# Three seams of an encoder-layer kernel: what is loaded ahead of a fence, when the attention keys are loaded, and where the last normalised tile of the attention is finished

## The chip, the cores and the metric

One Trainium2 chip, all 8 of its cores, one launch. Every core runs the same program on its own share of the batch and exchanges nothing with the others. The metric is the device time of the slowest core in microseconds. The kernel before takes 2602.86 us as the median of three runs (2597.04 to 2604.36).

## The reference

One layer of a streaming encoder, for a prompt group (8 sequences of 2048 rows) and a sample group (32 sequences of 32 rows behind a cache of 2048 keys). In short:

```
mod = silu(c) @ w_cond + b_cond            # nine groups of 1024: shift, scale, gate, three times
x = LN(ALPHA*x + 0.5*(1+g1)*SwiGLU1(x*(1+sc1) + sh1))
h = x*(1+sc2) + sh2
z = h @ w_in                               # retention q,k,v,gate | attention q,k,v | indexer q,k,weights
o_ret = head_norm(retention(rq, rk, rv)) * silu(rg)
o_att = attention over the 256 keys that the indexer scores highest
x = LN(ALPHA*x + (1+g2)*(concat(o_ret, o_att) @ w_out))
x = LN(ALPHA*x + 0.5*(1+g3)*SwiGLU2(x*(1+sc3) + sh3))
```

It returns x of both groups, the new keys, values and indexer keys, and the retention states.

## The kernel before, in words

A core holds one prompt sequence and four sample sequences: 17 tiles of 128 rows, numbers 0 to 15 the prompt, number 16 the four samples. Four stages follow each other, and between two of them stands `fence`: every engine waits, one semaphore after the other, until every semaphore of the stage has its last value; only then does it start its program of the next stage. PE multiplies, DVE and ACT read its results out of PSUM, POOL (GpSimd) does small work and issues the loads that cast float32 to bf16, SP issues the other DMAs. The order of each engine's work is a list that the program writes out (`ffn_order`, `second_order`, `third_order`), and each engine walks it in that order and stops at each wait.

**First feed-forward** (`ffn_stage(c, 1)`). The modulation, then up and gate products over two blocks of rows (9 tiles, 8 tiles), each followed by the down products, one step `("d", i)` per tile. POOL feeds the weights through a ring of six slots. Per tile the normalised rows go to DRAM as bf16 (`c.NS`) and the rows with gain and bias as float32 (`c.XS`).

**Second stage** (`second_stage`). Per tile: PE transposes the normalised rows (`NBI`), DVE applies the input columns `XG` and `XH` (layer-norm gain and bias folded into scale and shift, three small instructions, lines 1033 to 1036, after a wait for the last of five constant loads, `b_cn` 4), PE multiplies by nine groups of `w_in`, and DVE, POOL and ACT do rotary, retention and layout. SP's program starts with `NBI` and the rotary table `TAB` of tile 0 (256 and 512 KB), five constants, the four retention states `S0` of the samples (256 KB each), then `NBI` and `TAB` of tile 1. POOL's program starts with four weight groups and three cache pieces, then waits for `S0` (`b_s0` 3), casts it (line 1126), and only then does the rotary sums `QKb` (lines 1134, 1135), which PE transposes in step `("rt", 0)` (line 886), between the fifth and the sixth product group of tile 0.

**Third stage** (`third_stage`). It works in rounds over `TILES = [1, 3, 5, ..., 15, 16, 14, ..., 2, 0]`: in round r the indexer scores (`X`) of the tile of rank r, bisection for the threshold (`bk`) of ranks r-1 and r-2, attention (`Q`, `V`) of rank r-3. After a tile's last attention unit come `F`, `T` and `W`: divide, transpose, output product and layer norm. POOL works out the norm's constants and, one tile late, multiplies by gain and adds bias (`affine`); ACT normalises; SP stores (`store`) both forms. Queries and head weights of rank r+2 are loaded by `iload` at the end of the scores of rank r (step `Xe`); those of ranks 0 and 1 come earlier. POOL makes the diagonals of the head weights (`diag`, line 1745) when they have landed. SP's program starts with the keys and values of all 17 tiles, two DMAs each:

```
for t in range(NT):
    e.dma_start(out=KT[:, t, :, :]..., in_=c.ATS[t][:, 512:1024])
    e.wait_ge(*at("c_one", 0))
    e.dma_start(out=V[:, t, :, 0:64], in_=c.VTS[t]...)      # 128 rows, 8 runs of 128 bytes each
```

After tile 3 it loads gate rows, gain and bias of the norm (seven DMAs), after tile 16 the first indexer keys of the cache (`ikload`, eight DMAs); then it walks the list. PE waits for keys in groups of four tiles.

**Second feed-forward** (`ffn_stage(c, 2)`). As the first, without the modulation. SP loads the nine input tiles of the first block from `c.NS2`, then the gain and bias columns `LC`, gain, bias and gate rows; DVE needs `LC` for its input columns (line 499), with which DVE and ACT evict the transposed tiles (lines 492, 495, 434). Tiles go in the order 0 to 16.

## Time and profile before

| | |
|---|---|
| median of three runs | 2602.86 us |
| the profiled execution, its time | 2611.38 us |
| its span, slowest core (core 2) | 2610.1 us; the other cores 2584.1 to 2598.5 us |
| busy, share of the span | PE 77%, PEld 38%, DVE 38%, ACT 36%, POOL 35% |
| chain that ended last | PE 51%, issue 11%, POOL 10%, DVE 9%, DMA 8%, ACT 6%, SP's queue 4% |

How to read it: PE is the engine that is busy most, but its busy share sums four stages. The page cuts the span in 40 slices of 65 us; PE is busy nine tenths or more in the feed-forwards and one tenth in the slices where the second stage hands over to the third (1044 to 1109 us) and the third to the second feed-forward (2023 to 2088 us); the slice where the first feed-forward ends (587 to 652 us) has four tenths. The fences stand there. The third stage between them is a chain over all engines.

### The profile page before, as it was taken

What the parts mean: (1) busy time and instruction counts of PE and PEld (TensorE: products, weight loads), DVE (VectorE), ACT (ScalarE), POOL (GpSimd) and SP (SyncE); (2) the same over time, 40 slices, a digit from 0 to 9 for tenths busy, and PEclk for the clock granted to TensorE, in tenths of its full rate; (3) what the DMA queues carried; (4) which work ended last, traced back from release to release, by engine and by line L of the source; (5) the groups of instructions that cost most, each with busy time, mean ns of one, the idle gap of its engine ahead of it and who ended that gap; (6) DMA issues with size and microseconds to landing.
All of it is one profiled execution on the core that took longest, in us unless ns stands there. A gap on an engine that the chain in (4) does not pass through costs nothing.

```text
span 2610.1 us, 41658 instructions; the slowest of 8 cores (2584.1 to 2610.1 us)
## 1 busy us (share of the span) xinstructions
PE 1999.1 (77%) x12864; PEld 996.8 (38%) x13091; DVE 994.0 (38%) x1856; ACT 928.2 (36%) x1571; POOL 903.0 (35%) x1498
## 2 busy tenths in 40 slices
PE   1999999874788888136777787878745199999997
PEld 1545444432344444002233334533322045544443
DVE  0212431122344444237666664155432132253224
ACT  1221421111244444136666664366543031141111
POOL 1001441124355566235543333134452201053015
PEclk9999999987899999556667666576656599999998
DMA  9577558774777785721011025701011547534402
GB/s 168 95 116 117 123 117 145 115 170 128 164 184 171 180 175 115 149 54 34 27 35 43 29 58 117 143 31 37 27 45 61 132 90 124 101 117 98 80 17 97
DMA packets 215076, 262.91 MB, mean 101 GB/s; under 512 B 119871, under 2 KB 148292, under 8 KB 213582
## 3 DMA queue, kind: packets, MB, share of 16 engines
q0 software_dynamic: 54896, 112.75, 27.9%
q1 hardware_dynamic: 159966, 147.48, 19.0%
q8 instruction: 112, 1.84, 0.3%
q14 instruction: 102, 0.84, 0.1%
HBM read 302.65 MB, written 76.56 MB: 145 GB/s over the span
## 4 chain that ended last, share of the span: by engine, by line
PE 51%; issue 11%; POOL 10%; DVE 9%; DMA 8%; ACT 6%; SPq 4%; DVEq 0%; POOLq 0%; ACTq 0%
PE p_pA L611 12%; PE p_pB L617 12%; PE p_pY L663 7%; PE p_Gb L878 6%; PE p_P L1583 3%; DMA s_XR<-xin 2%; PE p_P L1521 2%; DMA s_BIG<-w_condP 2%; PE p_P L1519 2%; POOL s_XO L370 1%; PE p_Yc L1459 1%; ACT s_E L1609 1%; ACT s_JA L1602 1%; POOL s_Tc L1801 1%; POOL s_T L368 1%
## 5 line engine op out<-in xcount | busy, mean ns | idle before, releaser
L611 PE MATMUL p_pA<-s_BIG 128*128 128x512 bf16 (+1 forms) x1710 | 360.2, 351 | 21.7 <-ACT s_S L457 7.5
L617 PE MATMUL p_pB<-s_BIG 128*128 128x512 bf16 (+1 forms) x1732 | 358.8, 348 | 1.5
L663 PE MATMUL p_pY<-s_WD,s_H 128*128 128x512 bf16 x1464 | 325.6, 381 | 19.8 <-DVE s_T L540 14.8
L526 DVE TENSOR_TENSOR s_H<-s_S,p_pB 128x512 bf16<-128x512 f32 (+1 forms) x220 | 133.4, 608 | 532.9 <-PE p_pB L617 523.0
L457 ACT ACTIVATE s_S<-p_pA 128x512 f32<-128x512 f32 (+1 forms) x220 | 117.2, 534 | 524.0 <-PE p_pA L611 524.0
L1679 DVE TENSOR_SCALAR_CACHE_REDUCE s_JD<-s_I,s_BS 128x256 bf16<-128x256 f32 (+14 forms) x270 | 235.9, 874 | 167.4 <-POOL s_BS L1773 157.9
L1602 ACT ACTIVATE s_JA<-s_I,s_BS 128x256 bf16<-128x256 f32 (+14 forms) x270 | 222.1, 822 | 160.4 <-POOL s_BS L1773 92.2
L1609 ACT ACTIVATE s_E<-p_P 128x1024 bf16<-128x1024 f32 x153 | 155.8, 1018 | 234.8 <-PE p_P L1521 161.9
L611 PEld LDWEIGHTS p_pA<-s_BIG 128*128 128x128 bf16 x1760 | 158.7, 99 | 184.9 <-issue 28.8
L617 PEld LDWEIGHTS p_pB<-s_BIG 128*128 128x128 bf16 x1760 | 160.1, 98 | 168.8 <-issue 4.9
L663 PEld LDWEIGHTS p_pY<-s_WD,s_H 128*128 128x128 bf16 x1496 | 145.7, 98 | 193.3 <-issue 23.2
L1519 PE MATMUL p_P<-s_NB,s_M 128*128 128x512 bf16 x241 | 126.8, 526 | 91.0 <-DVE s_M L1693 31.6
L1766 POOL TENSOR_SCALAR s_BS<-s_BS 128x1 f32<-128x1 f32 x270 | 74.1, 274 | 305.7 <-ACT s_JA L1602 196.2
L1478 PE MATMUL p_P<-s_IKT,s_iqT 64*128 64x512 bf16 (+3 forms) x320 | 93.4, 489 | 112.8 <-DMA s_IWc<-iw_scratch 43.5
L878 PE MATMUL p_Gb<-s_BIG,s_XMb 128*128 128x512 bf16 x655 | 160.0, 384 | 25.1 <-DVE s_XMb L1049 23.1
L1521 PE MATMUL p_P<-s_qT,s_KT 64*128 64x128 bf16 x1096 | 143.5, 271 | 22.4 <-ACT s_R L1595 6.9
L1459 PE MATMUL p_Yc<-s_R,s_DIAG 128*128 128x512 bf16 (+4 forms) x326 | 127.8, 488 | 30.6 <-DVE s_I L1738 14.0
L466 ACT ACTIVATE s_T<-s_T,s_mv 128x1024 f32<-128x1024 f32 x34 | 42.2, 1241 | 238.4 <-DVE s_mv L560 238.4
L355 POOL DMA_DIRECT2D s_BIG<-f2gu x44 | 23.7, 541 | 289.8 <-PE p_pB L617 284.2
L1521 PEld LDWEIGHTS p_P<-s_qT,s_KT 64*128 64x128 bf16 x1096 | 81.0, 115 | 111.7 <-issue 111.7
L1646 DVE TENSOR_SCALAR s_R<-p_P 128x1024 bf16<-128x1024 f32 (+4 forms) x90 | 95.1, 1056 | 71.6 <-PE p_P L1478 67.2
L1773 POOL TENSOR_SCALAR s_BS<-s_BS,s_HK 128x1 f32<-128x1 f32 x270 | 104.1, 386 | 48.2 <-POOL s_BS L1768 45.0
(199 smaller groups left out, 2773.2 us busy)
## 6 DMA issues: line engine op xcount, KB each, us to landing
s_BIG<-f1gu POOLq DMA_DIRECT2D x44, 512.0 KB, 8.4
s_BIG<-f2gu POOLq DMA_DIRECT2D x44, 512.0 KB, 6.1
s_BIG<-w_condP POOLq DMA_DIRECT2D x36, 512.0 KB, 10.5
ct_scratch<-s_PO SPq DMA_DIRECT2D x40, 256.0 KB, 3.5
s_XR<-xin SPq DMA_DIRECT2D x17, 512.0 KB, 8.3
xs_scratch<-s_XO SPq DMA_DIRECT2D x17, 512.0 KB, 3.9
s_TAB<-k_rtab SPq DMA_DIRECT2D x17, 512.0 KB, 6.9
s_XRc<-xs_scratch SPq DMA_DIRECT2D x17, 512.0 KB, 4.0
```

Of the source, the lines that this page charges most:

```text
L457: e.activation(out=S[m % 2][:, 0:sn], in_=pA[m % 2][:, 0:sn], func=AF.Silu).then_inc(*hit(s + "_s", m))
L526: e.tensor_tensor(out=H[:, st[2], s0:s0 + sn], in0=S[m % 2][:, 0:sn], in1=pB[m % 2][:, 0:sn], op=ALU.mult).then_inc(*hit(s + "_h", m))
L611: ins = e.matmul(pA[m % 2][:, 0:sn], lhsT=w[:, 0, kc, :], rhs=xmT[:, kc, s0:s0 + sn], start=(kc == 0), stop=(kc == 7))
L617: ins = e.matmul(pB[m % 2][:, 0:sn], lhsT=w[:, 1, kc, :], rhs=xmT[:, kc, s0:s0 + sn], start=(kc == 0), stop=(kc == 7))
L663: ins = e.matmul(pY[half][:, :], lhsT=H[:, f, l0:l0 + 128], rhs=WD[:, f, half * 512:(half + 1) * 512], start=(f == 0), stop=(f == NFC - 1))
L878: ins = e.matmul(G[m % 3][:, 0:n], lhsT=XM[t % 2][:, kc, :], rhs=WI[g][:, kc, :], start=(kc == 0), stop=(kc == 7))
L1459: ins = e.matmul(Y[:, 0:n], lhsT=DIAG[rank[t] % 2][:, 2 * i + par, :], rhs=R[x % 3][:, par, 0:n], start=(i == 0 and par == 0), stop=(i == ...
L1519: e.matmul(bank[:, par, :], lhsT=mask, rhs=NB4[:].rearrange("p a b -> p (a b)"), start=True, stop=True)
L1521: ins = e.matmul(bank[:, par, i * 128:(i + 1) * 128], lhsT=KT[rows, j, i, :], rhs=q[rows, i, :], start=False, stop=True, skip_group_check= ...
L1602: e.activation(out=JA[:, 0:na], in_=I[r % 3][:, 0:na], func=AF.Sign, scale=-1.0, bias=BS[r % 3][:, 3:4], accum_out=BS[r % 3][:, 4:5]).then ...
L1609: e.activation(out=E[g % 4][:], in_=P[turn[st] % 2][:].rearrange("p a (b n) -> p (a b) n", n=128), func=AF.Exp, scale=0.125).then_inc(*hit ...
L1679: e.tensor_scalar(out=JD[:, 0:nk - na], in0=I[r % 3][:, na:nk], scalar1=BS[r % 3][:, 3:4], scalar2=None, op0=ALU.is_gt, op1=ALU.add, accum ...
```

## The change

- First feed-forward: `lnc1` is loaded at its start, DVE works out the input columns of the second stage behind the last modulation step, and SP loads the normalised tiles 0 and 1 (`NBI`) at step `("d", 12)`. The fence keeps their two semaphores out of its waits.
- Second stage: SP issues `TAB` 0, `TAB` 1, four constants, then `S0`. The three column instructions at DVE's start are gone, and the wait for constants stands with the first reader.
- Third stage: keys of two tiles are loaded at the start, then gate rows, gain, bias, `ikload`; in each `Xe`, after `iload`, SP loads keys up to the pair of the tile of that rank. PE waits for pairs.
- Third stage's last tile: its constants, normalisation, affine step (with the affine step of the tile before it) and store are no longer in the third stage's programs but in those of the second feed-forward: ACT first thing, POOL behind the first six ring loads, SP behind `LC` and the nine input tiles. The fence leaves their semaphores out. The norm's tensors are shared by both stages.
- Second feed-forward: tiles go in the order of `TILES`; SP loads `LC` first; gain, bias and gate rows are loaded after a wait for the last tile.

```
+            NR = c.NR                                            # ffn_stage 2
...
         def sp(e):
             if which == 2:
+                e.dma_start(out=LC[:], in_=A["lnc2"]).then_inc(*hit(s + "_lc", 0, 16))
                 for t in range(9):
-                    e.dma_start(out=H[:, 13 + t, 0:1024], in_=x_bf[t * 128:(t + 1) * 128, :])...
+                    e.dma_start(out=H[:, 13 + t, 0:1024], in_=rows_of(x_bf, tile[t]))...
+                c.tail_sp(e)
             if which == 1:
...
+                e.dma_start(out=c.LC[:], in_=A["lnc1"]).then_inc(*hit("u_lc", 0, 16))
...
+            if which == 2:
+                e.wait_ge(*at("c_x", NT - 1))
             e.dma_start(out=LNG[:], ...)
...
+                    if t == 12 and which == 1:
+                        for j in range(2):
+                            e.wait_ge(*at(s + "_ns%d" % j, j))
+                            normalised(c, e, j)
...
             for _ in range(2):                                   # pool, ring loads 5 and 6
                 item(e, keys[nxt])
                 nxt += 1
+            if which == 2:
+                c.tail_pool(e)
...
+            if which == 2:                                       # act, ahead of its order
+                c.tail_act(e)
...
+                    if st[1] == 5:                               # dve, after the last modulation step
+                        e.wait_ge(*own(s + "_mod"))
+                        e.wait_ge(*at("u_lc", 0))
+                        input_columns(e, c.XG[:], c.XH[:], c.LC, 3, s + "_modc")
...
-        fence(c, keep=["sw_w%d" % g for g in range(5)] if which == 1 else ())
+        fence(c, keep=["sw_w%d" % g for g in range(5)] + ["b_nb0", "b_nb1"] if which == 1 else ())
...
         def sp(e):                                               # second_stage
             load(e, 0)
-            for i, (dst, src) in enumerate(((LC, "lnc1"), (GC, "gc"), ...
+            load(e, 1)
+            for i, (dst, src) in enumerate(((GC, "gc"), (CMASK, "cmask"), (ACOS, "acos"), (ASIN, "asin"))):
...
-            load(e, 1)
...
         def dve(e):
-            e.wait_ge(*at("b_cn", 4))
-            ... three instructions for XG and XH
...
         def sp(e):                                               # third_stage
             e.dma_start(out=POW2[:], ...)
-            for t in range(NT):  ... KT, V of every tile, gate rows and norm rows after t == 3
+            kv = [0]
+            keys(e, kv, 2)
+            gate_rows(c, e, GB, 0, "c_gb")
+            e.dma_start(out=LNG[:], ...)
+            e.dma_start(out=LNB[:], ...)
             ikload(e, 0)
             ikload(e, 1)
...
                     if r + 2 < NT:
                         iload(e, r + 2)
+                    keys(e, kv, (TILES[r] | 1) + 1 if st[1] < 16 else 16)
+                    if st[1] == 16:
+                        keys1(e, 16)
...
-            store(e, NT - 1)
+            c.tail_sp = lambda e: store(e, NT - 1)
...
-            normalise(e, NT - 1)
+            c.tail_act = lambda e: normalise(e, NT - 1)
...
-                elif k == "W":
-                    ... constants of tile i, then affine(e, i - 1)
+                elif k == "W" and wno[st[1]] < NT - 1:
+                    constants(e, wno[st[1]])
+            c.tail_pool = last_tile
+
+        def last_tile(e):
+            constants(e, NT - 1)            # its last line is affine(e, NT - 2)
             affine(e, NT - 1)
...
-        fence(c)
+        fence(c, keep=("c_res", "c_n1", "c_var", "c_root", "c_rs", "c_n", "c_nb", "c_p", "c_x", "c_ns0", "c_ns1", "c_xs0", "c_xs1"))
```

## Rows read from the trace of the kernel before

**Rows 1.** Busy time by stretch: us, then busy us (instructions) of PE, PEld, DVE, ACT, POOL.

```profile
634.00:663.00 29.00, 1.50 (x10) 1.01 (x11) 2.96 (x5) 0.00 (x0) 4.40 (x7) 0.50 0.90 164
...
1083.00:1126.00 43.00, 0.49 (x4) 0.26 (x4) 0.00 (x0) 0.00 (x0) 0.42 (x1) 0.52 0.90 186
...
2057.00:2095.00 38.00, 3.98 (x33) 3.40 (x35) 5.41 (x7) 5.81 (x16) 3.34 (x6) 0.50 0.95 226
```

The last three columns are PE's granted clock, the DMA engines' busy share and GB/s.

**Rows 2.** Chain that ended last, whole span: start us, us, what.

```profile
526.29 35.05 DMA s_XR<-xin
...
653.71 19.26 DMA s_S<-sret
...
1122.27 3.10 DMA s_IWc<-iw_scratch
...
2053.64 2.59 DMA x_scratch<-s_XOc
2063.11 23.65 DMA s_LC<-lnc
```

**Rows 3.** Who waited for whom, 630 to 690 us: us, times, longest.

```profile
DVE s_XG L1033 <- DMA s_ASIN<-k_asin: 37.8, 1, 37.8
POOL s_S0b L1126 <- DMA s_S<-sret: 33.2, 1, 33.2
...
PE p_TQ L886 <- POOL s_QKb L1135: 3.7, 1, 3.7
```

**Rows 4.** PE in order of time, start of the second stage: start, us, [idle before].

```profile
638.41 1.01 PE L864 MATMUL p_TX<-s_identb,s_NBI 128*128 128x128 bf16 x8 [22.87 <-DMA s_NBI<-n_scratch]
662.52 4.42 PE L878 MATMUL p_Gb<-s_BIG,s_XMb 128*128 128x512 bf16 x10 [23.10 <-DVE s_XMb L1049]
```

**Rows 5.** SP's queue in order of time, start of the second stage.

```profile
637.90 26.49 SPq L810 DMA_DIRECT2D s_S<-sret  x4
```

**Rows 6.** DVE in order of time, end of the third stage and next start.

```profile
2038.21 1.23 DVE L1716 TENSOR_TENSOR s_Tc<-p_P,s_GBc 128x1024 f32<-128x1024 f32 x1 [8.80 <-PE p_P L1583]
...
2042.71 0.15 DVE L1730 TENSOR_SCALAR s_mvc<-s_mvc 128x1 f32<-128x1 f32 x1
2086.86 0.20 DVE L499 TENSOR_TENSOR s_XG<-s_MODT,s_LC 128x40 f32<-128x40 f32 x1 [43.99 <-DMA s_LC<-lnc]
```

**Rows 7.** SP's queue in order of time, start of the third stage.

```profile
1074.15 9.63 SPq L1360 DMA_DIRECT2D s_KT<-at_scratch  x1
...
1089.69 0.66 SPq L252 DMA_DIRECT2D s_GBc<-gate_scratch  x1
...
1093.20 0.71 SPq L1360 DMA_DIRECT2D s_KT<-at_scratch  x1
...
1117.78 3.98 SPq L1422 DMA_DIRECT2D s_IKR<-ct_scratch  x8
```

**Rows 8.** SP's queue, a retention load inside the rounds.

```profile
1214.28 0.43 SPq L1397 DMA_DIRECT2D s_ORc<-or_scratch  x1
```

**Rows 9.** PE in order of time: an output product, then the second feed-forward's start.

```profile
1246.51 1.91 PE L1583 MATMUL p_P<-s_WO,s_ORc 128*128 128x512 bf16 x4
...
2062.03 1.01 PE L596 MATMUL p_tp<-s_identb,s_H 128*128 128x128 bf16 x8 [23.93 <-DMA s_H<-n_scratch]
2071.81 1.87 PE L596 MATMUL p_pY<-s_identb,s_H 128*128 128x128 bf16 x16 [8.77 <-DMA s_H<-n_scratch]
...
2094.91 3.19 PE L611 MATMUL p_pA<-s_BIG 128*128 128x512 bf16 x7 [3.52 <-ACT s_BIG L434]
```

**Rows 10.** SP's queue, the second feed-forward's input tiles.

```profile
2058.57 4.49 SPq L315 DMA_DIRECT2D s_H<-n_scratch  x9
```

**Rows 11.** POOL in order of time, end of the third stage and next start.

```profile
2046.44 2.34 POOL L1803 TENSOR_TENSOR s_XOc<-s_Tc,s_LNBc 128x1024 f32<-128x1024 f32 x1
...
2059.15 3.35 POOL L355 DMA_DIRECT2D s_BIG<-f2gu  x6 [5.59 <-issue]
```

**Rows 12.** ACT in order of time, the last tile's cast.

```profile
2045.47 1.04 ACT L1628 CAST s_NBc<-s_Tc 128x1024 bf16<-128x1024 f32 x1
```

More of the change, by code:

```diff
@@ L246, in ffn_items, with __init__ @@
     return items
+class Norm:
+    def __init__(self, c, es):
+        self.GB = c.sb(es, "GB", [128, 2, D])
+        self.LNG = c.sb(es, "LNG", [128, D])
+        self.LNB = c.sb(es, "LNB", [128, D])
+        self.T = [c.sb(es, "T%d" % i, [128, D]) for i in range(2)]
+        self.XR = [c.sb(es, "XR%d" % i, [128, D]) for i in range(2)]
+        self.XO = [c.sb(es, "XO%d" % i, [128, D]) for i in range(2)]
+        self.st = [c.sb(es, "st%d" % i, [128, 2, 6]) for i in range(2)]
+        self.mv = [c.sb(es, "mv%d" % i, [128, 4]) for i in range(2)]
 def gate_rows(c, e, GB, i, name):
@@ L261, in ffn_stage @@
     order = ffn_order(which)
+    tile = list(range(NT)) if which == 1 else TILES
     s = "u" if which == 1 else "w"
@@ L334, in sp @@
                     t = st[1]
+                    if t == 12 and which == 1:
+                        for j in range(2):
+                            e.wait_ge(*at(s + "_ns%d" % j, j))
+                            normalised(c, e, j)
+                    if t == 0 and which == 2:
+                        for j in range(2):
+                            e.wait_ge(*own("c_xs%d" % j))
+                        e.wait_ge(*at("c_res", NT - 1))
                     if t >= 2:
                         e.wait_ge(*at(s + "_res", t - 2))
-                    e.dma_start(out=XR[t % 2][:], in_=x_res[t * 128:(t + 1) * 128, :]).then_inc(*hit(s + "_xr%d" % (t % 2), t, 16))
+                    e.dma_start(out=XR[t % 2][:], in_=rows_of(x_res, tile[t])).then_inc(*hit(s + "_xr%d" % (t % 2), t, 16))
                     if t >= 1:
@@ L358, in xload @@
             name = "sw_" + s + "xb%d" % t if t < 9 else "sw_" + s + "xc%d" % (t % 3)
-            e.dma_start(out=dst, in_=x_bf[t * 128:(t + 1) * 128, :]).then_inc(*hit(name, t, 16))
+            e.dma_start(out=dst, in_=rows_of(x_bf, tile[t])).then_inc(*hit(name, t, 16))
         def affine(e, i):
@@ L429, in act @@
                         if t == 1:
-                            e.wait_ge(*at(s + "_mod", 0))
+                            e.wait_ge(*at(s + "_mod", 0 if which == 1 else "xh"))
                         xfree(e, t)
@@ L530, in dve @@
                     T_, st2, mv_ = T[i % 2], st_[i % 2], mv[i % 2]
-                    kind = 0 if i < 16 else 1
+                    kind = 0 if tile[i] < 16 else 1
                     if i == 0:
@@ L535, in dve @@
                         e.wait_ge(*at(s + "_gst", 1))
+                    if i < 2 and which == 2:
+                        e.wait_ge(*at("c_x", 15 + i))
                     if i >= 2:
@@ L555, in dve, with input_columns @@
                     turn(e, i)
+        def input_columns(e, xg, xh, lc, j, name):
+            m = c.MODT[:, 8 * j + 8:8 * j + 16, :]
+            e.tensor_tensor(out=xg, in0=m, in1=over(lc[:, 0, :], 2, [128, 8, 5]), op=ALU.mult).then_inc(*hit(name))
+            e.tensor_tensor(out=xh, in0=m, in1=over(lc[:, 1, :], 2, [128, 8, 5]), op=ALU.mult).then_inc(*hit(name))
+            e.wait_ge(*own(name))
+            e.tensor_tensor(out=xh, in0=xh, in1=c.MODT[:, 8 * j:8 * j + 8, :], op=ALU.add).then_inc(*hit(name, "xh"))
         def turn(e, i):
@@ L713, with normalised @@
 G_N = [512, 512, 512, 512, 512, 512, 512, 136, 512]
+def normalised(c, e, t):
+    e.dma_start(out=c.NBI[t % 2][:], in_=c.NS[t * 128:(t + 1) * 128, :]).then_inc(*c.tk.hit("b_nb%d" % (t % 2), t, 16))
 def first_queries(c, e, r):
@@ L747, in second_stage @@
         TAB = [sb("TAB%d" % i, [128, 8, 2, 64]) for i in range(2)]
-        NBI = [sb("NBI%d" % i, [128, D], BF16) for i in range(2)]
         XF = sb("XFb", [128, 8, 128])
@@ L848, in load @@
                 e.wait_ge(*at("b_xt", t - 2))
-            e.dma_start(out=NBI[t % 2][:], in_=c.NS[t * 128:(t + 1) * 128, :]).then_inc(*hit("b_nb%d" % (t % 2), t, 16))
+            if t >= 2:
+                normalised(c, e, t)
             if t >= 2:
@@ L1399, in sp, with keys1, keys @@
                     store(e, wno[st[1]] - 1)
-            store(e, NT - 1)
+            c.tail_sp = lambda e: store(e, NT - 1)
+        def keys1(e, t):
+            e.dma_start(out=KT[:, t, :, :].rearrange("p a b -> p (a b)"), in_=c.ATS[t][:, 512:1024]).then_inc(*hit("c_kt%d" % (t // 2), t, 16))
+            e.wait_ge(*at("c_one", 0))
+            e.dma_start(out=V[:, t, :, 0:64], in_=c.VTS[t].rearrange("p (h d) -> p h d", d=64)).then_inc(*hit("c_kt%d" % (t // 2), ("v", t), 16))
+        def keys(e, kv, n):
+            while kv[0] < n:
+                keys1(e, kv[0])
+                kv[0] += 1
         def store(e, i):
```

129 lines of the change are left out of this document (54 added, 75 removed).

## The prediction, before the change was run

> **What bounds the kernel now.** I read the page first (the 40 slices: PE falls to one or four tenths at three places), then the chain of waits in order of time, and then, at each of the three places, the busy times by stretch, the waits and each engine's instructions in order of time. At the seams no engine bounds anything; the DMA rings do. From 634 to 663 us PE works 1.5 of 29 us, from 1083 to 1126 us 0.5 of 43, from 2057 to 2095 us 4.0 of 38, while the DMA engines are 90 to 95% busy [rows 1]. The chain names what ends last there: the retention states S0 (19.3 us), the head weights of rank 2 (3.1 us, behind a long row of issues), and an 8 KB load, LC, that takes 23.7 us because it is issued behind nine input tiles [rows 2]. So each part is priced by asking which transfer ends last once the named one is out of the way.
>
> **Seam A, first feed-forward to second stage.** Removed: DVE's 37.8 us of waiting for the constants [rows 3] and the first tile's trip. PE's transposes ran at 638.4 us, when NBI 0 had landed, and its first products at 662.5 [rows 4]; with both waits gone, and 1.0 us of transposes and DVE's two instructions in place of the load, the products can run at about 638, 24 us earlier. What is late next: POOL. It sits at S0 for 33.2 us, and PE's transposes of step rt of tile 0 wait for POOL's rotary sums [rows 3]. S0 ended at 653.71 + 19.26 = 673.0 us [rows 2]. PE walks its list in order, so after five product groups of tile 0 it stands at rt as before, until S0 is there and POOL has cast it and done its sums. Nothing in the change takes that wait away. Does S0 land at another time? In SP's queue the 512 KB of TAB 1 now stand ahead of S0 (they were behind it) and the 256 KB of NBI 0 do not: 256 KB more in front. But NBI 0 and 1, 512 KB, leave the stretch altogether. If the bytes of the stretch decide, at 164 GB/s [rows 1], S0 comes 3.2 us earlier; if SP's own pace decides, 2.1 MB (by the tiles' shapes) up to the end of S0 between 634 and 673 us, 54 GB/s, then 256 KB cost 4.9 us. I take 0, between them, with -3 and +5 as ends.
> The Trainium skill ("DMA: Bandwidth & Descriptors", Queues, rings and completion order) says that descriptors are started in the order of a ring and that each DMA engine takes turns between rings packet by packet. By that rule the 4.9 us would be paid, and the sum below would be 47 instead of 52 us; the four issues of S0 that took 26.5 us [rows 5] agree that SP's ring was full, but don't tell the pace.
> Added in the first feed-forward: three DVE instructions of 0.2 us each (the same operation in [rows 6]), and three small issues on SP ahead of or among its loads. They stand just before the 35 us for which the down products wait for a residual tile [rows 2]: 0. NBI 0 and 1 are issued at step d 12, when both tiles have been stored for long; SP loses two issues of under 0.5 us and residual tile 12 stands behind 512 KB, 3.2 us at 164 GB/s; it is issued two tiles ahead of its use: 0, or 3.2 us once if that cover were gone.
>
> **Seam B, second to third stage.** The scores of rank 2 and POOL's diagonals both wait for the iload of rank 2, and after it everything follows in a chain (thresholds of tile 3, and so on); the four compute engines have 0.9 us of work among them in 43 us [rows 1]. SP's row of issues before it, from [rows 7]: the third key load is stuck 9.63 us until 1083.8; two pairs, until 1089.69; gate rows and norm rows, 3.5 us, until 1093.20; 13 pairs, 24.6 us, until 1117.78; ikload 4.0 us; iload, whose last landing is at 1122.27 + 3.10 = 1125.4 [rows 2]. Now 15 of the 17 pairs are gone from this row. I leave the stuck 9.63 us (in front of it stand the same two key pairs and the output weights), then 3.5 + 4.0 + 0.8 us of issues: 1092.1, and landing after 3.1 us, 1095, if nothing is queued. By bytes, gate and norm rows and ikload are 3.1 MB; at 186 GB/s [rows 1] from 1083.8 that is 1100.7, and 3.1 us after it 1103.8. I take 1098, nearer to the row of issues since the 128-byte runs of V, which made the queue slow, are mostly gone: 27 us. Ends: 1092 (the stuck issue shortens too) and 1105, 20 to 33 us.
> The removed 30 DMAs come back four at a time in rounds 1 to 7 and two in round 8. In SP's order they stand behind iload, so diagonals don't wait for them, and ahead of the next query load and the F loads. A pair costs 24.6/13 = 1.9 us, four DMAs 3.8 us a round. The retention load of one round was issued at 1214.28 [rows 8] and its product ran at 1246.51 [rows 9]: 32 us of cover. Cost 0; the end is 3.8 us in each of seven rounds, 27 us, if that cover were gone. Keys are loaded two rounds before PE asks for them.
>
> **Seam C, third stage to second feed-forward.** Before: DVE's first instruction of the last tile ends at 2038.21 + 1.23 = 2039.4 [rows 6], the last store lands at 2056.2 [rows 2], SP starts at 2058.57 [rows 10], POOL at 2059.15 [rows 11]: the fence costs 2.3 and 2.9 us after the last event. LC lands at 2086.8, the first product starts at 2094.91 [rows 9], 8.05 us behind the columns at 2086.86 [rows 6].
> After: the last event that the fence still waits for is DVE's first instruction, so POOL starts its ring loads at 2039.4 + 2.9 = 2042.3, 17 us earlier, and has issued six at 2045.7. SP does not get the same. It still has the store of the tile before the last in the third stage, and that waits for the affine step, which POOL now does behind the six issues and behind the last tile's constants. From DVE's last small instruction (end 2042.86, [rows 6]) to the end of that affine step (2046.44 + 2.34 = 2048.78, [rows 11]) it took 5.9 us; so it ends at 2045.7 + 5.9 = 2051.6, later than before. SP issues the store, passes the fence (2.3 us): LC at about 2054.2, the tiles from 2054.7, tile index 3 at 2056.2, only 4 us earlier than before. ACT's normalisation of the last tile took until 2046.51 [rows 12], 3.7 us behind DVE's last instruction; now it ends near 2050, before any input tile is there: 0. POOL's last affine step ends by 2057, behind six slots already filled: 0.
> Next late: tiles 1 to 3. The first tile landed 3.5 us after its issue (2062.03 against 2058.57), the next three 11.3 us after theirs (2071.81 against about 2060.5) [rows 9, 10], with six ring loads beside them. Now the ring loads have a start of 12 us. So they land between 2059.7 and 2067.5; I take 2062, nearer the first. LC, at the head, lands by 2058. The product starts 8.05 us behind the later of them, 2070: 25 us earlier. Ends: 2067 and 2075.5, 28 and 19 us. Behind it tiles 4 to 8, issued by 2059, are needed some 6 us behind the first product (seven products took 3.19 us, [rows 9], and the second half as many); the 2 MB of norm and gate rows now come after all of them, and are needed only when the down products of the block begin: 0. The order of tiles changes no shape.
>
> **Sum.** 0 + 27 + 25 = 52 us less than the profiled execution's 2611.4 us (its span of 2610.1 and 1.3 around it): 2559. That execution is 8.5 us above the median of the runs, 2602.9; against the median the forecast is 2551 us.
>
> **The rivals.**
> Seam A pays: if S0 lands early enough not to hold POOL, PE's 24 us there are gained: 2551 - 24 = 2527. For it: DVE's wait is the longest of the seam [rows 3]. Against it: POOL's wait ends 10 us behind PE's first product and the change moves nothing ahead of POOL's wait except bytes.
> Seam B is eaten: the third stage starts earlier, but what the keys no longer hold is then held by something else in the first rounds, so the 27 us are paid later: 2578. For it: the same bytes must still pass. Against it: in the rounds the load queue has 32 us of cover, and the engines are idle to the last microsecond before iload lands [rows 1].
> Slower: SP gets stuck in the rounds. Its issue of a key load was stuck for 9.63 us behind two pairs [rows 7]. If each of the eight groups sticks SP so long and the query loads or the stores behind it hold PE and POOL, that is 77 us: 2628. It decides from 52/8 = 6.5 us a round on the path. For it: the four DMAs of a group are of the kind that got stuck. Against it: the 2 MB of output weights ran beside them then, the later 13 pairs went at 1.9 us each, and there is cover. The Trainium skill ("DMA: Bandwidth & Descriptors", Specifications) wants 512 bytes and more per transfer for full rate, and V's runs have 128; no row here separates that from the weights' share.
>
> **How the numbers follow.** Forecast 0.70; seam A pays 0.10; seam B eaten 0.14; SP stuck 0.06, half of it far enough to be slower and half just cancelling the gain. The likeliest case's own range is 2539 to 2569 (ends -3/+5, 20/33, 19/28 us; the sums -64 and -34 from 2603). With the second rival and a few us of spread between runs the range is 2533 to 2580; what it leaves out is the first and the third rival, 0.16. A difference of 0.3%, 8 us, is about what a measurement of this kernel can tell from none. Faster by more: 0.94; within: 0.03; slower: 0.03.
>
> **What would show it.** Seam A: POOL's wait for S0 still ends near 39 us behind the fence, and PE has a new idle stretch of over 20 us ahead of step rt. Seam B: the issue of rank 2's queries within 25 us of the stage's first DMA, and PE idle ahead of rank 2 for some 16 us instead of the 43 of [rows 1]. Seam C: LC landing within 5 us, PE's idle time from the last output product to the first up product near 32 us instead of 57, SP's first tile 12 us behind POOL's first ring load. Wrong: an S0 that lands 10 us earlier or later, output products that wait for retention tiles, or a first up product that still follows a load by 8 us after 2080.

## The result, and the profile after

After the change the kernel takes 0.9844 of the time before (95% interval 0.9812 to 0.9876). The three undisturbed runs took 2556.81, 2558.06 and 2566.94 us; a fourth, 2727.79 us, had the cores of a die at a lower clock and is left out here, as such runs are everywhere below. Five further rounds gave 0.9846 (0.9824 to 0.9869). So the change is worth 40 us of 2602; 52 had been forecast, 2551 us against about 2562 measured. The profiled execution took 2556.81 us, with a span of 2555.5 us on core 3.

The views that follow are those of the groups before, in after's profiled execution. First the busy times of three stretches, to be held against [rows 1]: us, then busy us (instructions) of PE, PEld, DVE, ACT, POOL, PE's granted clock, the DMA engines' share and GB/s.

```profile
655.00:673.00 18.00, 2.94 (x7) 0.73 (x5) 0.00 (x0) 1.22 (x2) 5.06 (x9) 0.59 0.75 177
1076.00:1098.00 22.00, 0.00 (x0) 0.00 (x0) 0.69 (x1) 0.00 (x0) 0.00 (x0) 0.55 1.04 229
2004.00:2029.00 25.00, 0.00 (x0) 0.00 (x0) 1.99 (x7) 2.29 (x2) 13.02 (x12) 0.50 0.93 174
```

The idle stretches of PE are still there, with the DMA engines' share at 0.75 to 1.04 beside it; in seam C POOL now works 13 of the 25 us. PE's wait at seam B was 43 us long and is 22; from the last output product to the first up product it was 57 us on the profiled core of before and is 39 on that of after; in seam A PE now works first and idles afterwards. At the seams the chain of waits names the same things last as [rows 2], but for LC, whose place an input tile has taken (start us, us, what):

```profile
633.99 14.37 SPq L855
648.40 19.41 DMA s_S<-sret
...
1070.18 10.13 SPq L270
1090.61 7.58 DMA s_IWc<-iw_scratch
...
2018.88 14.17 DMA s_H<-n_scratch
```

**Seam A.** Who waited for whom from 618 to 690 us (us in total, times, longest), and PE in order of time; they answer [rows 3, 4]:

```profile
POOL s_S0b L1165 <- DMA s_S<-sret: 33.5, 1, 33.5
PE p_TQ L931 <- POOL s_QKb L1174: 15.2, 1, 15.2
...
PE p_TX L1000 <- DMA s_PK<-ck: 7.7, 1, 7.7
```

```profile
636.12 9.70 PE L923 MATMUL p_Gb<-s_BIG,s_XMb 128*128 128x512 bf16 x32 [2.91 <-DVE s_XMb L1086]
653.51 1.01 PE L1000 MATMUL p_TX<-s_identb,s_PK 128*128 128x128 bf16 x8 [7.70 <-DMA s_PK<-ck]
...
673.10 1.01 PE L931 MATMUL p_TQ<-s_identb,s_QKb 128*128 128x128 bf16 x8 [15.16 <-POOL s_QKb L1174]
```

DVE's 37.8 us of waiting are gone and PE's first products run 4 us behind its first transposes; before it was 24. But POOL waits for S0 as long as it did (33.5 us, [rows 3] 33.2), and PE stands at step rt until POOL's sums are there.

**Seam B.** SP's queue in order of time, which answers [rows 7]:

```profile
1064.05 0.35 SPq L1390 DMA_DIRECT2D s_POW<-k_pow  x1
...
1070.18 10.13 SPq L270 DMA_DIRECT2D s_GB<-gate_scratch  x1
...
1085.55 4.55 SPq L1465 DMA_DIRECT2D s_IKR<-ct_scratch  x8
1090.25 0.32 SPq L1458 DMA_DIRECT2D s_iqT<-at_scratch  x1
```

The 15 pairs are gone from the row. An issue of 10 us is still in it: now a gate row is stuck behind two pairs where a third pair was. The load of rank 2's weights goes out at 1090.61 us, 26.6 us behind the stage's first issue, and PE waits 22.4 us for it, about half of the 43 us before:

```profile
1098.33 1.04 PE L1521 MATMUL p_P<-s_IKT,s_iqT 64*128 64x512 bf16 x4 [22.42 <-DMA s_IWc<-iw_scratch]
```

**Seam C.** POOL, SP, DVE and PE in order of time; they answer [rows 11, 10, 6, 9]:

```profile
2003.56 3.34 POOL L382 DMA_DIRECT2D s_RING<-f2gu  x6 [5.34 <-issue]
...
2010.38 2.34 POOL L1852 TENSOR_TENSOR s_XO<-s_T,s_LNB 128x1024 f32<-128x1024 f32 x1
```

```profile
2012.79 0.32 SPq L1450 DMA_DIRECT2D x_scratch<-s_XO  x1
2016.37 0.33 SPq L330 DMA_DIRECT2D s_LC<-lnc  x1
2016.76 5.95 SPq L332 DMA_DIRECT2D s_H<-n_scratch  x9
```

```profile
2026.54 0.20 DVE L594 TENSOR_TENSOR s_XG<-s_MODT,s_LC 128x40 f32<-128x40 f32 x1 [20.78 <-DMA s_LC<-lnc]
```

```profile
2029.67 1.01 PE L638 MATMUL p_tp<-s_identb,s_H 128*128 128x128 bf16 x8 [28.68 <-DMA s_H<-n_scratch]
2033.19 1.86 PE L638 MATMUL p_pY<-s_identb,s_H 128*128 128x128 bf16 x16 [2.50 <-DMA s_H<-n_scratch]
...
2040.19 3.57 PE L653 MATMUL p_pA<-s_xmT,s_RING 128*128 128x512 bf16 x8 [4.29 <-ACT s_xmT L465]
```

The store at 2012.79 follows the affine step that ends at 2010.38 + 2.34 = 2012.72 us: SP waited for POOL, and its loads go out 13 us behind POOL's. LC then takes 10.1 us and the first tile 12.9.

One execution's slowest core is a poor witness for a few us, so four stretches were taken on each core of the profiled execution from rows like these, and the median over the eight cores stands in the table, in us. A: end of POOL's last affine step in the first feed-forward to the transposes of step rt of tile 0. A2: from there to step rt of tile 3. B: second stage's last transposes to the start of POOL's diagonals of rank 2. C: last output product to first up product. The ratio is that of the times to before, with its interval. The lower rows are the experiments.

| kernel | A | A2 | B | C | ratio |
|---|---|---|---|---|---|
| before | 48.1 | 67.9 | 68.0 | 58.4 | |
| after | 47.3 | 68.1 | 43.1 | 36.3 | 0.9844 (0.9812 to 0.9876) |
| after_again | 48.7 | 68.0 | 44.2 | 36.9 | 0.9846 (0.9824 to 0.9869) |
| a_only | 47.8 | 67.9 | 66.6 | 58.3 | 1.0004 (0.9993 to 1.0015) |
| b_only | 48.1 | 67.1 | 43.0 | 57.8 | 0.9897 (0.9876 to 0.9918) |
| c_only | 48.8 | 67.5 | 67.0 | 37.5 | 0.9922 (0.9894 to 0.9950) |
| cast_late | 32.8 | 65.8 | 43.3 | 34.8 | 0.9763 (0.9736 to 0.9789) |
| s0_late | 23.5 | 76.5 | 42.6 | 34.3 | 0.9762 (0.9739 to 0.9785) |
| il_first | 48.0 | 68.1 | 26.4 | 35.8 | 0.9773 (0.9749 to 0.9796) |
| sp_free | 47.7 | 68.4 | 43.5 | 25.1 | 0.9809 (0.9780 to 0.9838) |
| few_ring | 47.8 | 67.8 | 43.1 | 35.7 | 0.9840 (0.9811 to 0.9869) |
| sp_free_few | 47.4 | 67.8 | 43.1 | 23.4 | 0.9789 (0.9754 to 0.9823) |
| three | 32.6 | 66.4 | 26.3 | 25.8 | 0.9671 (0.9651 to 0.9691) |
| three_few | 32.6 | 66.2 | 26.1 | 23.1 | 0.9642 (0.9620 to 0.9663) |

### The profile page after: what moved, and what is told of

Same layout as the page of the kernel before. It is cut to its first block, busy times and chain, and to the rows that moved or that the text cites. A ratio compares the mean times of both kernels' runs of the same rounds, so it can differ in the third digit from the quotient of the medians.

```text
span 2555.5 us, 41913 instructions; the slowest of 8 cores (2518.2 to 2555.5 us)
## 1 busy us (share of the span) xinstructions
PE 2019.5 (79%) x13091; PEld 994.1 (39%) x13091; DVE 993.6 (39%) x1856; ACT 927.7 (36%) x1571; POOL 899.8 (35%) x1498
## 4 chain that ended last, share of the span: by engine, by line
PE 51%; POOL 11%; issue 10%; DVE 9%; DMA 8%; ACT 6%; SPq 4%; DVEq 0%; POOLq 0%; ACTq 0%
PE p_pA L653 13%; PE p_pB L659 12%; PE p_Gb L923 6%; PE p_pY L705 5%; PE p_P L1626 3%; DMA s_XR<-xin 2%; PE p_P L1562 2%; PE p_P L1564 2%; DMA s_BIG<-w_condP 2%; POOL s_XO L397 2%; ACT s_JA L1645 2%; POOL s_T L395 1%; PE p_Yc L1502 1%; ACT s_E L1652 1%; POOL s_T L1850 1%
## 5 line engine op out<-in xcount | busy, mean ns | idle before, releaser
L1562 PE MATMUL p_P<-s_NB,s_M 128*128 128x512 bf16 x272 | 139.9, 514 | 105.5 <-DVE s_M L1736 35.0
L653 PE MATMUL p_pA<-s_BIG 128*128 128x512 bf16 (+1 forms) x880 | 185.6, 355 | 9.6 <-ACT s_S L488 3.3
L653 PE MATMUL p_pA<-s_xmT,s_RING 128*128 128x512 bf16 (+1 forms) x880 | 181.4, 349 | 6.1 <-ACT s_xmT L465 4.3
L659 PE MATMUL p_pB<-s_BIG 128*128 128x512 bf16 (+1 forms) x880 | 181.3, 349 | 0.0
L659 PE MATMUL p_pB<-s_xmT,s_RING 128*128 128x512 bf16 (+1 forms) x880 | 180.1, 348 | 0.0
L1502 PE MATMUL p_Yc<-s_R,s_DIAG 128*128 128x512 bf16 (+4 forms) x360 | 134.9, 477 | 21.4 <-DVE s_I L1781 13.4
L382 POOL DMA_DIRECT2D s_RING<-f2gu x44 | 23.7, 542 | 280.3 <-PE p_pB L659 274.9
```

The lines of the kernel that those rows point to most:

```text
L653: ins = e.matmul(pA[m % 2][:, 0:sn], lhsT=w[:, 0, kc, :], rhs=xmT[:, kc, s0:s0 + sn], start=(kc == 0), stop=(kc == 7))
L659: ins = e.matmul(pB[m % 2][:, 0:sn], lhsT=w[:, 1, kc, :], rhs=xmT[:, kc, s0:s0 + sn], start=(kc == 0), stop=(kc == 7))
L1502: ins = e.matmul(Y[:, 0:n], lhsT=DIAG[rank[t] % 2][:, 2 * i + par, :], rhs=R[x % 3][:, par, 0:n], start=(i == 0 and par == 0), stop=(i == ...
L1562: e.matmul(bank[:, par, :], lhsT=mask, rhs=NB4[:].rearrange("p a b -> p (a b)"), start=True, stop=True)
```

## The experiments

### One part at a time: a_only, b_only, c_only

Each has the edits of one seam of the diff and the order of before at the other two. Here and below the edits are shown against after, without the switches that select them.

> Only the edits of seam A (input columns and the first two normalised tiles loaded in the first feed-forward); seams B and C in the order of before. Theory: POOL's wait for the retention states S0 takes over all that DVE's wait gives up, so the stretch from the last product of the first feed-forward to the transposes of step rt of tile 0 (48.1 us before, 47.3 after, median over the cores) stays at 47 to 48 us, and the time at 2602 us within 6. Rival 1 (the parts help each other or hide each other): the stretch is 35 us or less here and the gain of after was masked by something in B or C; time near 2590. Rival 2 (seam A costs something that after's trace lays elsewhere): slower by 5 us or more.

> Only the edit of seam B (keys and values loaded two pairs at the start and the rest round by round). Theory: the stretch from the second stage's last product to the diagonals of rank 2 falls from 68.0 to 43 us and nothing is paid back in the rounds (diagonals 4 to 12 stay at 416 us, before 416.0, after 413.5): time 2602 - 25 = 2577 us. Rival (eaten in the rounds; after's own third stage was helped by the other edits): the rounds grow by 10 to 25 us, time 2590 to 2602.

> Only the edits of seam C (last tile's norm and stores inside the second feed-forward, tiles in the attention's order, LC first). Theory: the stretch from the last output product to the first up product falls from 58.4 to 36 us, and LC lands some 10 us after its issue as in after: time 2602 - 22 = 2580 us. Rival (the shift of the earlier seams changed how the cores meet at this one): 2590 or more, or a landing of LC within 5 us and a stretch of 30 us.

Measured: 1.0004, 0.9897 and 0.9922, that is 1 us more, 27 and 20 us less. The stretches B and C fell in the kernel that has their edit by about as much as in after, and moved by no more than 1.4 us in the others; A moved in none. The parts are independent within that, seam A's is worth nothing, and nothing is paid back in the rounds: from rank 4's diagonals to rank 12's it took 416.7 us before, 412.9 in b_only and 414.2 in after (medians; single cores have 409 to 422). c_only gained 20 us where 22 were expected, and its interval reaches from 13 to 28; LC took 8.4 to 11.2 us on its eight cores, as expected.

### Seam A: who holds the line, cast_late

POOL's cast of S0, first read at tile 16, leaves the head of POOL's list:

```
-            e.wait_ge(*at("b_s0", 3))
-            for b in range(4):
-                e.tensor_copy(out=S0b[b][:], in_=S0[b][:]).then_inc(*hit("b_s0b", b))
             for st in order:
+                if st[0] == "op" and 4 <= st[1] < 8:
+                    b = st[1] - 4
+                    if b == 0:
+                        e.wait_ge(*at("b_s0", 3))
+                    e.tensor_copy(out=S0b[b][:], in_=S0[b][:]).then_inc(*hit("b_s0b", b))
```

> The kernel after, but POOL casts the four retention states S0 one each ahead of steps op of tiles 4 to 7, not ahead of everything; all loads stay where they are. The cast is first read at tile 16. Theory (POOL's place in line is what ate seam A): PE no longer waits for POOL's rotary sums; step rt of tile 0 comes right behind PE's wait for the first cached-key piece (it ended at 653.5 us on the core where rt was at 673.1), so the stretch from the first feed-forward's last product to rt falls from 47.3 by 15 to 20 us, some of it given back when the next weights or tiles land late: time 2562 - 15 = 2547 us (2542 to 2555). Rival (the seam is bound by the bytes of its loads, whoever waits): rt comes earlier but tile 0's later products wait for the head weights, and by step rt of tile 3 less than 5 us are left: 2557 to 2562 us.

PE and POOL in order of time in cast_late, on its slowest core:

```profile
659.55 1.01 PE L1018 MATMUL p_TX<-s_identb,s_PK 128*128 128x128 bf16 x8 [8.12 <-DMA s_PK<-ck]
...
663.59 0.61 PE L949 MATMUL p_TQ<-s_identb,s_QKb 128*128 128x128 bf16 x8
```

```profile
647.67 0.72 POOL L1208 TENSOR_TENSOR s_QKb<-s_Q 128x256 bf16<-128x256 f32 x1 [6.83 <-DVE s_Q L1127]
```

POOL's sums start 16 us ahead of step rt, and PE reaches rt without a wait for them: the 15.2 us of after are gone. The stretch fell by 14.5 us and A2 by 2.3; the time by 0.8%, 21 us, somewhat more than the theory's 15 (the intervals of the two ratios hold the 17 us of the two stretches as well). With no load moved, POOL's place in line is shown to be what ate seam A's gain. It is that gain rather than one of its own: before the change PE waited 3.7 us for POOL's sums [rows 3], so moving the cast alone could have given no more than that there (an estimate; no run has it).

### Seam A: what is late next, s0_late

```
             for st in order:
                 if st[0] == "x" and st[1] >= 1 and st[1] + 1 < NT:
                     load(e, st[1] + 1)
+                    if st[1] == 2:
+                        for b in range(4):
+                            e.dma_start(out=S0[b][:], in_=A["sret"][b].rearrange("h k v -> k h v")).then_inc(*hit("b_s0", b, 16))
...
         def pool(e):
+            pload(e, 0)
             for g in range(5, 9):
...
-                if g > 5:
+                if g > 6:
                     pload(e, g - 6)
```

> As cast_late, and two loads of seam A change places: SP issues the four loads of S0 behind the loads for tile 3 instead of at the seam, and POOL issues the first cached-key piece ahead of the head weights 5 to 8 instead of behind 5 and 6. In cast_late PE still waited 8.1 us for that piece ahead of step rt. Theory: the piece, at the head of its queue, is no longer late; what is late next is weight group 5, 1.25 MB behind the seam's first POOL issue, about 13 us at the 97 GB/s at which POOL's first 2.25 MB came in cast_late; the stretch to step rt falls from 32.8 to about 24 us (23 to 28): 2540 - 8 = 2532 us. Rival (bytes): groups 6 to 8 are now the late ones and the stretch from rt of tile 0 to rt of tile 3 (65.8 us) grows by as much: 2538 to 2542 us.

PE in order of time in s0_late, on its slowest core:

```profile
647.87 0.61 PE L949 MATMUL p_TQ<-s_identb,s_QKb 128*128 128x128 bf16 x8
...
653.35 2.95 PE L941 MATMUL p_Gb<-s_WI,s_XMb 128*128 128x512 bf16 x8 [2.70 <-DMA s_WI<-w_inP]
...
659.35 0.61 PE L1018 MATMUL p_TX<-s_identb,s_PK 128*128 128x128 bf16 x8 [2.62 <-DMA s_PK<-ck]
...
664.94 3.22 PE L941 MATMUL p_Gb<-s_WI,s_XMb 128*128 128x512 bf16 x8 [4.51 <-DMA s_WI<-w_inP]
```

The stretch to rt fell to 23.5 us as the theory said, and A2 grew by 10.7: the rival held. PE waits 2.7 + 2.6 + 4.5 = 9.8 us for weights and the second piece, which it had not done, and the time did not move (0.9762 beside 0.9763). Two loads changed places at once here, so it isn't shown which of them is paid for; that bytes are what is left fits the DMA engines' share of 1.00 from 643 to 659 us in cast_late, in which PE waits 8.1 us for the first piece.

### Seam B: iload ahead of the rest, il_first

SP's row of keys, gate rows, norm rows and ikload moves behind the second iload:

```
             e.dma_start(out=POW2[:], in_=A["pow2"]).then_inc(*hit("c_p2", 0, 16))
-            keys(e, kv, 2)
-            gate_rows(c, e, GB, 0, "c_gb")
...
-            ikload(e, 1)
             for st in order:
                 if k == "Xe":
                     r = rank[st[1]]
                     if r + 2 < NT:
                         iload(e, r + 2)
+                    if r == 0:
+                        continue
                     keys(e, kv, (TILES[r] | 1) + 1 if st[1] < 16 else 16)
+                    if r == 1:
+                        rows()
```

> The kernel after, but in the third stage SP issues the head weights and queries of ranks 2 and 3 (iload) ahead of the first two key pairs, the gate and norm rows and ikload, not behind them; everything else stays. Theory (seam B is SP's row of issues, the stuck 10 us in it above all): iload of rank 2 goes out when PE has done rank 0's scores, near 1071 us instead of 1090 on after's profiled core, and lands within 4 us; the stretch from the second stage's last product to rank 2's diagonals falls from 43.1 to 27 us (25 to 31); the keys, 16 us later, still have cover. Time 2562 - 15 = 2547 us (2543 to 2551). Rival 1 (bytes: 2 MB of output weights fill the DMA engines, so iload waits wherever it stands): stretch 36 us or more, 2555 to 2562. Rival 2 (the keys are then late for the first attention products): the stretch falls, and the stretches from diagonals 2 to 8 (193.7 us) grow by about as much: 2558 to 2562.

SP's queue and PE in order of time in il_first, on its slowest core, where the stage's first issue stands at 1067.71 us:

```profile
1072.96 0.34 SPq L1516 DMA_DIRECT2D s_iqT<-at_scratch  x1
...
1083.33 2.76 SPq L1485 DMA_DIRECT2D s_KT<-at_scratch  x1
...
1088.75 0.86 SPq L272 DMA_DIRECT2D s_GB<-gate_scratch  x1
```

```profile
1082.57 0.63 PE L1579 MATMUL p_P<-s_IKT,s_iqT 64*128 64x512 bf16 x4 [2.09 <-DMA s_IWc<-iw_scratch]
```

PE's wait for rank 2's weights falls from 22.4 to 2.1 us, the stretch from 43.1 to 26.4 as expected, the time by 0.7%, 19 us, and diagonals 2 to 8 lose 1.2 us of it again. So the place in SP's row is what held seam B. The bytes of rival 1 are there too: the weights landed 8 to 10 us behind their issue on the eight cores, beside the 2 MB of output weights, and not within 4; PE's products of ranks 0 and 1 cover all of that but the 2.1 us on this core. The long issue is gone as well: with the iloads first, no single issue of the same keys and rows takes over 2.8 us. What made it stick at 1070 us stays open. On the eight cores of after it ended 2.5 to 3.4 us ahead of the landing of the output weights, and in il_first the keys go out 13 us into the stage instead of at its start; that the output weights held it isn't shown.

### Seam C: SP's place and the ring loads, a square of four

sp_free takes one store out of SP's way; few_ring splits POOL's ring loads; sp_free_few does both.

```
             def tail(e):
+                store2(e, NT - 2)
                 store(e, NT - 1)
             c.tail_sp = tail
...
         def store(e, i):
             store1(e, i)
-            store2(e, i)
+            if i != NT - 2:
+                store2(e, i)
```

```
-            for _ in range(4):
+            for _ in range(2):
                 item(e, keys[nxt])
                 nxt += 1
-            for _ in range(2):
-                item(e, keys[nxt])
-                nxt += 1
             c.tail_pool(e)
+            for _ in range(4):
+                item(e, keys[nxt])
+                nxt += 1
```

(store1 is the store of the normalised tile, store2 that of the residual tile.)

> The kernel after, but the store of the tile before the last's residual (store 15, which waits for POOL's affine step) goes behind the nine input loads of the second feed-forward. Theory 1 (SP's place in line, as the prediction saw it): SP passes the fence with POOL, LC and the tiles are issued some 12 us earlier; they now run beside the six ring loads and take 14 to 18 us to land instead of 10 to 14; the stretch from the last output product to the first up product falls from 36.3 to 28 us (26 to 31): 2562 - 8 = 2554 us. Rival (bytes: six ring loads and nine tiles are 5.4 MB, 26 us at the 205 GB/s of after's window, wherever the tiles stand): the stretch stays at 33 to 37 us, 2559 to 2563 us.

> As sp_free, and POOL issues only two of the six ring loads ahead of the last tile's norm, four behind it. Theory 1 with sharing (the ring loads' bytes are what stretches the landing of LC and the tiles): LC lands within 5 us, the first tile within 6, the stretch falls to 20 to 25 us, 4 us or more under sp_free: 2548 to 2551 us. Rival (the landing is slow for a reason in the loads themselves, or all cores load at once): within 2 us of sp_free.

> The kernel after, but POOL issues two of the six ring loads ahead of the last tile's norm and four behind it; SP's order is that of after, so LC and the tiles stand behind store 15. It completes the square with sp_free and sp_free_few. Theory (the six ring loads, issued 13 us ahead, are what made LC take 10.1 us and the first tile 12.9): store 15 goes out 2 us earlier, LC is issued with 1 MB of ring loads ahead of it and lands within 5 us, the first tile's transposes run within 7 us of its issue; the stretch at seam C falls from 36.6 to 32 us (30 to 33), 2562 - 5 = 2557 us. Rival (the ring loads are not the cause; the loads of all cores together are, or the tiles' own bytes): LC takes 8 us or more again, the stretch is 34 to 37 us.

SP's queue and PE in sp_free:

```profile
2006.08 0.33 SPq L333 DMA_DIRECT2D s_LC<-lnc  x1
2006.46 6.23 SPq L335 DMA_DIRECT2D s_H<-n_scratch  x9
```

```profile
2010.53 1.01 PE L648 MATMUL p_tp<-s_identb,s_H 128*128 128x128 bf16 x8 [6.62 <-DMA s_H<-n_scratch]
2025.73 1.87 PE L648 MATMUL p_pY<-s_identb,s_H 128*128 128x128 bf16 x16 [14.19 <-DMA s_H<-n_scratch]
```

PE in sp_free_few, where the tiles were issued from 2006.62 us:

```profile
2020.59 1.87 PE L648 MATMUL p_pY<-s_identb,s_H 128*128 128x128 bf16 x16 [8.38 <-DMA s_H<-n_scratch]
```

SP's queue and PE in few_ring:

```profile
2015.38 0.33 SPq L333 DMA_DIRECT2D s_LC<-lnc  x1
2015.77 6.06 SPq L335 DMA_DIRECT2D s_H<-n_scratch  x9
```

```profile
2024.13 1.01 PE L648 MATMUL p_tp<-s_identb,s_H 128*128 128x128 bf16 x8 [23.10 <-DMA s_H<-n_scratch]
2036.68 1.86 PE L648 MATMUL p_pY<-s_identb,s_H 128*128 128x128 bf16 x16 [11.54 <-DMA s_H<-n_scratch]
```

The lists of DMA issues of after and few_ring give LC's landing and, as the middle one of three, that of store 15 (KB, us):

```profile
x_scratch<-s_XO SPq DMA_DIRECT2D x3, 512.0 KB, 9.7
...
s_LC<-lnc SPq DMA_DIRECT2D x1, 8.0 KB, 10.1
```

```profile
x_scratch<-s_XO SPq DMA_DIRECT2D x3, 512.0 KB, 3.4
...
s_LC<-lnc SPq DMA_DIRECT2D x1, 8.0 KB, 2.9
```

On all eight cores LC took 6.8 to 11.5 us in after, 1.5 to 3.8 in few_ring, 1.5 to 3.1 in sp_free. So six ring loads issued 13 us ahead are what held LC; two of them don't, nor do six that begin at the same time. Between them and LC stands store 15, which SP issues 3.6 us ahead of LC on the same queue: in after it took 8.2 to 10.3 us, and LC landed 2.0 to 5.1 us behind it; in few_ring it took 2.6 to 3.4 us and had landed before LC was issued. Whether LC waited for this store or for the ring loads themselves, no run separates.

But LC was not what set the seam. By the medians over the cores, the first tile came 3.7 us behind its issue in few_ring (11.0 in after), but tiles 1 to 3 came 13.9 us behind the first tile's issue (13.4), and the stretch stayed at 35.7 us; on the profiled cores, shown above, the same figures are 8.4 (12.9) and 20.9 (16.4). The four ring loads that POOL now issues right behind LC run beside these tiles: on five of the eight cores tile 3 landed 0.2 us behind the second of the four. My theory had 32; the rival's number came out, without its cause. SP's place is what counts: sp_free moved SP's loads from 12.8 us behind POOL's first ring load to 0.4 ahead of it and took 11.2 us off the stretch, more than either side had expected, though tiles 1 to 3, beside six ring loads, came 15.7 us behind the first tile's issue (median; 19.3 on the profiled core).

Two ring loads beside them brought that to 12.6 (14.0) and the stretch to 23.4 us, 1.7 less than sp_free; I had expected 4 or more, so here the rival's "within 2 us" was nearer, but not for its reason: on four cores something else ends last. DVE's three column instructions, 0.2 us each in after, took 1.8, 2.4 and 2.4 us on all eight cores of sp_free_few, while POOL did the last tile's affine steps, and PE waited 3.0 to 3.7 us on those four for the tile that DVE evicts behind them. DVE, POOL and PE on core 0:

```profile
1995.07 2.37 DVE L605 TENSOR_TENSOR s_XH<-s_MODT,s_LC 128x40 f32<-128x40 f32 x1
1997.55 2.38 DVE L607 TENSOR_TENSOR s_XH<-s_XH,s_MODT 128x40 f32<-128x40 f32 x1
```

```profile
1995.05 2.34 POOL L1912 TENSOR_TENSOR s_T<-s_T,s_LNG 128x1024 f32<-128x1024 f32 x1
1997.54 2.34 POOL L1914 TENSOR_TENSOR s_XO<-s_T,s_LNB 128x1024 f32<-128x1024 f32 x1
```

```profile
2002.84 1.01 PE L648 MATMUL p_tp<-s_identb,s_H 128*128 128x128 bf16 x8 [3.00 <-DVE s_xmT L536]
```

Each of the two ends 0.05 us behind POOL's. In sp_free, where the third alone begins just behind the start of such a step, it alone takes over 2 us (2.27). No run moves the two engines' work apart, so the cause is read from these times, not tested. The difference of the two kernels' times is within their intervals.

### All of it, and after once more: after_again, three, three_few

three has the edits of cast_late, il_first and sp_free on after; three_few also splits the ring loads.

> The kernel after, unchanged, timed in five rounds. By the medians over the cores of the three stretches it gained 0.8 + 24.9 + 22.1 = 48 us and the whole execution of the median core 51.9 us; by the time of the slowest core, in the first three rounds, 40 us (ratio 0.9844, interval 0.9812 to 0.9876). Theory 1 (the difference is spread of single executions: the first feed-forward alone differs by 10 us between cores): the ratio goes to 0.9815 to 0.983, 44 to 48 us. Theory 2 (the slowest core gains less than the median core, since all cores meet at shared memory): it stays at 0.984 to 0.985, 39 to 41 us.

> The edits of cast_late, il_first and sp_free together on the kernel after. Theory (the three seams are independent, as a_only, b_only and c_only were): the stretches are 33, 26 and 25 us as in each alone, and the gains over after, 14.5 + 15.4 + 11.2 us by those medians, add: 41 us, 2562 - 41 = 2521 us (2515 to 2528), ratio to before 0.967. Rival (a seam that is shorter pushes its bytes into the next stretch, or the cores drift into each other at shared memory): 2530 us or more.

> As the kernel with the three edits together, and POOL issues two ring loads ahead of the last tile's norm and four behind it, as in sp_free_few. The stretch at seam C was 25.1 us in sp_free and 23.4 in sp_free_few. Theory (with two ring loads the tiles 1 to 3 share the DMA engines with less): 1 to 2 us less than the other, 2519 us. Rival: the same within 1 us, or the ring runs dry in the first products and f2 to the first down product (177 us) grows: up to 3 us more.

three came to 0.9671 as forecast (0.967), and its stretches are those of each edit alone. three_few is the fastest kernel of this study: 0.9642 (0.9620 to 0.9663), 2507.18 to 2512.31 us, 93 us under before and 0.9642 / 0.9846 = 0.979 of after. The 7 us by which it beats three are more than the 2.7 us of its stretch C, and the intervals overlap slightly.

after_again gave 0.9846, the number of theory 2, but its reason falls. Over 26 executions of before and nine of after, for which the time of every core is known, the mean time went from 2602.5 to 2561.7 us, 40.8 less, and the mean of the median cores from 2592.1 to 2549.4, 42.6 less: the slowest core loses hardly anything against the others.

## Where the prediction held, and which of its steps failed

**Seam A: predicted 0, measured 0.8 less (after), 0.6 more (after_again), a_only 1.0004.** The mechanism stands in the trace as forecast: POOL's wait for S0 takes the place of DVE's. The stretch moved by no more than 1 us. By the 4.9 us that I had priced at 54 GB/s for the order of a ring (the Trainium skill, "DMA: Bandwidth & Descriptors", Queues, rings and completion order) it would have been 53 us, and it was 47.3 to 48.7: the price was not paid, which doesn't speak against the order. Why -3 and +5 came out at 0 no run shows, so that choice was in part luck. What I had not seen is the 7.7 us for a cached-key piece: PE's idle time ahead of rt came in two pieces, 7.7 + 15.2 us. For the same reason the rival "seam A pays" had the wrong price: 24 us were not to be had by freeing POOL, only 14.5 + 2.3 (cast_late), since the bytes come next (s0_late).

**Seam B: predicted 27, measured 24.9 and 23.8.** My row of issues ended 23.1 us behind the stage's first issue (1092.1 against 1069.0) and had the landing 3.1 us later; I then took 1098, 29.0 us behind it. In after the last issue starts at 26.6 us, since the rows and ikload that I had at 8.3 us took 10.7 once the stuck issue was over, and its landing took 7.6 us more: 34.1 us on this core, whose seam is the longest of the eight. The row by bytes (1103.8, or 34.8 us) was the better price here. So the failed step is the choice of 1098 on the ground that the slow key loads were "mostly gone": the other loads filled the DMA engines as well, at 229 GB/s. On the median core it cost 2 to 3 us. Of the two signs that I had set, both were missed on this core: the queries' issue at 26.2 us instead of within 25, and 22.4 us of idle PE instead of some 16. The stuck issue stayed, as assumed, 10.1 us for 9.6. The rivals fell: nothing was eaten in the rounds (414.2 us against 416.7), and SP was stuck in none of them, as the view of key-load issues in after shows (ns shortest/median/longest):

```profile
L1435 SPq DMA_DIRECT2D s_KT<-at_scratch x17: 422/641/3085, 1064.5 to 1403.1; - x17
```

**Seam C: predicted 25, measured 22.1 and 21.5.** The order of events was right: SP's loads 13 us behind POOL's ring loads (predicted 12), held by store 15. The failed step is "next late: tiles 1 to 3", with the landing of LC ahead of it. I gave LC 3.8 us (2054.2 to 2058) because SP issues it first, and tiles 1 to 3 5.8 us behind tile 3's issue (2056.2 to 2062), "nearer the first" of two rows, 3.5 and 11.3 us, because the ring loads had a head start. The head start worked the other way: LC took 6.8 to 11.5 us on the eight cores, so the sign "within 5 us" failed on all of them, and tiles 1 to 3 came 11.9 us behind tile 3's issue on the median core and 14.3 on the profiled one. The upper of the two rows was the better price. On the profiled core, whose seam C is the second longest of the eight, the first product came 37.9 us behind DVE's first instruction of the last tile where I had 30.6; on the median core the step cost 3 us of 25.

**The sum.** Predicted 52; the three stretches give 48 in after and 45 in after_again, the three kernels with one part each 46; whole executions give 40 to 43. The first 4 to 7 us are the sizes above. The rest, up to 8 us, is not found: no other stretch grew steadily, and the intervals of the ratios (6 to 8 us either way) hold both numbers. The result lies inside the range and 11 us above the forecast.

One thing flatters the forecast and should not: the two profiled executions differ by 2611.38 - 2556.81 = 54.6 us, near the 52 predicted. They are the longest of the 26 times of before and the shortest of the nine of after. Taken by themselves they would have shown a sum that isn't there.

## What to carry to other kernels

When a wait at a stage's start is removed, look through every in-order list that the next reader depends on for a wait whose result is needed much later, and move that instruction, not only the load: the cast that POOL did 16 tiles early hid all of seam A's gain. At these seams the order of issues on the queue with the first-needed load was worth more than an early start on another queue: one small iload moved ahead of a row gave 17 us, one store moved behind nine loads 11 us. Price a seam from many executions or from stretches on all cores; the slowest cores of two single executions differed here by 54.6 us where the means differ by 41.

## What the runs showed that I had not expected

An 8 KB load issued 13 us behind six 512 KB loads of another queue took 6.8 to 11.5 us on the eight cores, and 1.5 to 3.1 us when issued in the same microsecond as they were. A later start was the worse one: by then a store of 512 KB stood 3.6 us ahead in its own queue, and beside the six loads that store took 8.2 to 10.3 us where it took 2.6 to 3.4 in few_ring. The Trainium skill ("DMA: Bandwidth & Descriptors", Queues, rings and completion order) has each DMA engine take turns between rings packet by packet. Loads of two queues that land 0.2 us apart, as tile 3 and a ring load on five cores of few_ring, agree with that; how long such a turn is, no run here shows.

Taking that hold away (few_ring, 1.5 to 3.8 us) gave nothing, as tiles 1 to 3 came no sooner.

Three instructions of 0.2 us on DVE took 6.5 us together beside POOL's affine steps (sp_free_few and three_few, all eight cores). A change that moves work of one engine into a seam can so stretch another engine's small instructions there, and on some cores it did so on the path.
